# X of the triangular systems by a 32x32 block transposition on VectorE in place of products and turns on TensorE

## The edit

Every block of X^T up to level 4 lies inside a 32x32 block on the diagonal of a tile. After level 0 and after levels 1 to 4, VectorE now writes `xi` as the transposition of `xt` by blocks of 32x32, with the two halves of the tiles exchanged. TensorE's turns of `xt` after level 0 and ScalarE's copy of them go, as do the product for X at levels 1 to 4, ScalarE's interleaved copy `xs` of X^T that fed it, and VectorE's subtraction on `xi`. Level 5 stays as it was; level 6 needs no X.

```diff
--- before.py
+++ after.py
@@ -164,7 +164,7 @@
     "kvt_mm": "k and v turned", "vb_ok": "beta v, token-major", "ktok_ok": "k decayed to the chunk's end",
     "kk_mm": "k k^T", "kq_mm": "k q^T", "lt_ok": "strict triangle, transposed", "at_ok": "decayed k q^T",
     "ks_mm": "k x state", "r_ok": "right side of the triangular system",
-    "xt0_ok": "X^T after level 0", "xtr_mm": "X of it, in the bank", "xi0_ok": "X after level 0",
+    "xt0_ok": "X^T after level 0", "xi0_ok": "X after level 0",
     "olev_ok": "the triangle's part of a level, six per chunk", "z_mm": "O X of a level", "z_ok": "its copy",
     "xz_mm": "X Z and Z^T X^T of a level", "xi_ok": "X of a level, five per chunk", "xt_ok": "X^T of a level, six",
     "vn_mm": "new values", "vn_ok": "their copy", "ds_mm": "state update", "st_ok": "state",
@@ -727,13 +727,6 @@
                     mm = pe.matmul(fb[2][:, h * P:(h + 1) * P], chunk(c, h), state[:, h, :], start=True, stop=True)
                 mm.then_inc(sig["ks_mm"], 1)
 
-            def x_turn(c):
-                pe.wait_ge(sig["xt0_ok"], c + 1)
-                pe.wait_ge(sig["dec_ok"], 2 * c + 1)
-                for h in range(H):
-                    mm = pe.transpose(gb[0][:, x_at(h) * P:(x_at(h) + 1) * P], xt[:, xt_at(h), :], ident)
-                mm.then_inc(sig["xtr_mm"], 1)
-
             def lev_z(lev):
                 def go(c):
                     pe.wait_ge(sig["olev_ok"], 6 * c + lev)
@@ -755,7 +748,7 @@
                             pe.wait_ge(sig["at_ok"], 1)
                     else:
                         pe.wait_ge(sig["xt_ok"], 6 * c + lev - 1)
-                    if lev < NLEV - 1:
+                    if lev == NLEV - 2:
                         for i in range(2):
                             pe.matmul(gb[1][:, P * i:P * i + P], xs[:, i, :], zx[:, i, :], start=True, stop=True)
                     for i in range(2):
@@ -894,7 +887,7 @@
                 steps.setdefault((c, g), []).append(step)
 
             for c in range(NT):
-                for g, step in ((0, rows), (3, kk), ((7, 3, 5, 3)[c], kv_turn), (5, x_turn)):
+                for g, step in ((0, rows), (3, kk), ((7, 3, 5, 3)[c], kv_turn)):
                     put(c, g, step)
                 if c:
                     put(c, 3, k_state)
@@ -1128,10 +1121,6 @@
                 act.activation(by_pair(kd[:, 2, :]), chunk_end(gb[0]), ACT.Exp).then_inc(sig["dec_ok"], 1)
                 act.activation(dec[:, :, :], dec[:, :, :], ACT.Exp).then_inc(sig["dec_ok"], 1)
 
-            def a_x(c):
-                act.wait_ge(sig["xtr_mm"], c + 1)
-                act.copy(xi[:, :, :], four(gb[0])).then_inc(sig["xi0_ok"], 1)
-
             def key_squares(u):
                 act.wait_ge(sig["q_done"], u + 1)
                 act.activation(sq[:, u, :], kv[:, u, :], ACT.Square).then_inc(sig["sq_done"], 1)
@@ -1156,7 +1145,6 @@
                     small_exps()
                 if u == 2 * H - 1:
                     a_rows(0)
-                    a_x(0)
                 if u == 1:
                     evict(G_Q, q_tok)
                 if u == 5:
@@ -1175,8 +1163,8 @@
 
             def a_z(lev):
                 def go(c):
-                    if lev < NLEV - 1:
-                        act.wait_ge(sig["xt0_ok" if lev == 1 else "xt_ok"], c + 1 if lev == 1 else 6 * c + lev - 1)
+                    if lev == NLEV - 2:
+                        act.wait_ge(sig["xt_ok"], 6 * c + lev - 1)
                         act.copy(xs[:, :, :].rearrange("p i (g w b) -> p (i g) w b", w=2, b=1 << lev), interleaved(xt, lev))
                     act.wait_ge(sig["z_mm"], 6 * c + lev)
                     act.copy(zx[:, :, :], gb[0][:, 0:2 * P].rearrange("p (i c) -> p i c", i=2)).then_inc(sig["z_ok"], 1)
@@ -1264,7 +1252,6 @@
             for c in range(NT):
                 if c:
                     put(c, 1, a_rows)
-                    put(c, 5, a_x)
                 for lev in range(1, NLEV):
                     put(c, 4 + 2 * lev, a_z(lev))
                 put(c, 18, a_vn)
@@ -1603,6 +1590,11 @@
                                                   op0=ALU.mult, op1=ALU.mult)
                 return mm
 
+            def x_from_xt(done):
+
+                dve.transpose(xi[:, :, :].rearrange("p (w i) c -> p w i c", w=2),
+                              xt[:, :, :].rearrange("p (w i) c -> p w i c", w=2)[:, ::-1]).then_inc(done, 1)
+
             def v_kk(c):
                 dve.wait_ge(sig["dec_ok"], 2 * c + 1)
                 dve.tensor_tensor(kd[:, 1, :], kd[:, 1, :], gcols[:, c, Q_RK, :], ALU.mult).then_inc(sig["kd1_ok"], 1)
@@ -1617,6 +1609,8 @@
                                        lt[:, :, :].unsqueeze(1).broadcast_to([P, 2, 2, P]),
                                        msk[:, M_LEV0:M_LEV0 + 2, :].unsqueeze(2).broadcast_to([P, 2, 2, P]), ALU.mult))
                 dve.tensor_tensor(xt[:, :, :], tiles(ident), xi[:, :, :], ALU.subtract).then_inc(sig["xt0_ok"], 1)
+                dve.wait_ge(sig["xt0_ok"], c + 1)
+                x_from_xt(sig["xi0_ok"])
                 if c == LAST:
                     dve.wait_ge(sig["kq_mm"], 1)
                     rk_decay(lambda h: at[:, h, :], 2, c, True).then_inc(sig["at_ok"], 1)
@@ -1658,11 +1652,14 @@
             def v_lev(lev):
                 def go(c):
                     dve.wait_ge(sig["xz_mm"], 6 * c + lev)
-                    if lev < NLEV - 1:
+                    if lev == NLEV - 2:
                         v = interleaved(xi, lev)
                         dve.tensor_tensor(v, v, packed(gb[1], lev), ALU.subtract).then_inc(sig["xi_ok"], 1)
                     v = interleaved(xt, lev)
                     dve.tensor_tensor(v, v, packed(gb[2], lev), ALU.subtract).then_inc(sig["xt_ok"], 1)
+                    if lev < NLEV - 2:
+                        dve.wait_ge(sig["xt_ok"], 6 * c + lev)
+                        x_from_xt(sig["xi_ok"])
                 return go
 
             def v_state(c):
```

## The computation

```python
decay = jnp.exp(jnp.where(tril, gc[..., :, None] - gc[..., None, :], -jnp.inf))
L = jnp.where(strict, jnp.einsum('bhncd,bhnsd->bhncs', kb, k) * decay, 0.0)
eye = jnp.eye(C, dtype=f32)
Tm = lax.linalg.triangular_solve(eye + L, jnp.broadcast_to(eye, L.shape),
                                 left_side=True, lower=True)
u = jnp.einsum('bhncs,bhnse->bhnce', Tm, vb)
w = jnp.einsum('bhncs,bhnsd->bhncd', Tm, kb * jnp.exp(gc)[..., None])
...
v_new = u_i - w_i @ S ; S = S * exp(g_last) + (k_i decayed)^T @ v_new
```

## Baseline

| | |
|---|---|
| time, median of 3 runs | 389.12 us (388.72 to 389.22) |
| the profiled execution's own time | 388.03 us |
| its span, slowest core | 386.3 us (all cores 382.2 to 386.3) |
| TensorE matmul busy | 369.7 us, 96% |
| TensorE weight load busy | 249.9 us, 65% |
| VectorE busy | 186.9 us, 48% |
| ScalarE busy | 98.0 us, 25% |
| GpSimd busy | 52.1 us, 13% |
| chain that ended last | TensorE 92%, VectorE 3%, DMA 2%, issue 1%, ScalarE 1% |

### Profiler output for the unedited kernel

The page is one execution under the profiler, slowest core; times in us unless marked ns, Lnnn a source line. Parts: engine busy times, 40 slices in busy tenths (PEclk is TensorE's granted clock), DMA queues, the critical chain, the costliest instruction groups (busy, mean ns, idle before and its releaser), DMA issues.

```text
span 386.3 us, 9466 instructions; the slowest of 8 cores (382.2 to 386.3 us)
## 1 busy us (share of the span) xinstructions
PE 369.7 (96%) x4155; PEld 249.9 (65%) x4155; DVE 186.9 (48%) x466; ACT 98.0 (25%) x231; POOL 52.1 (13%) x68
## 2 busy tenths in 40 slices
PE   4999999999999999999999999999989999999992
PEld 1787777877888887876677766774764444446430
DVE  1748669887545957365422933224411324444202
ACT  3824254333232343212232133310001111011100
POOL 2000001503450314022530222000000000000000
PEclk9799999999999999999999999999999999999996
DMA  7999994818130202076644997448999999999401
GB/s 210 314 338 344 335 343 160 281 48 266 62 109 3 109 2 109 0 215 226 219 171 160 267 328 278 169 160 278 316 341 311 340 338 344 345 346 336 160 0 29
DMA packets 12889, 84.09 MB, mean 218 GB/s; under 512 B 1456, under 2 KB 1968, under 8 KB 3376
## 3 DMA queue, kind: packets, MB, share of 16 engines
q1 hardware_dynamic: 12848, 83.48, 64.4%
HBM read 83.21 MB, written 0.26 MB: 216 GB/s over the span
## 4 chain that ended last, share of the span: by engine, by line
PE 92%; DVE 3%; DMA 2%; issue 1%; ACT 1%; SPq 0%; DVEq 0%; ACTq 0%
PE acc L1048 10%; PE acc L512 8%; PE acc L483 6%; PE acc L485 6%; PE acc L484 6%; PE gb L1052 5%; PE fb L1069 5%; PE acc L515 4%; PE gb L745 4%; PE gb L512 3%; PE gb L762 3%; PE gb L760 3%; PE acc L523 2%; DMA ring<-wstream_in 2%; PE acc L557 2%; PE gb L515 2%
## 5 line engine op out<-in xcount | busy, mean ns | idle before, releaser
L483 PE MATMUL acc<-xg_h,w_h 128*128 128x512 f32 x112 | 47.4, 423 | 0.0
L485 PE MATMUL acc<-xg_h,w_l 128*128 128x512 f32 x112 | 43.9, 392 | 0.0
L484 PE MATMUL acc<-xg_l,w_h 128*128 128x512 f32 x112 | 43.8, 391 | 0.0
L1397 POOL TENSOR_TENSOR olev<-lt,msk 128x256 f32<-128x256 f32 x24 | 21.8, 916 | 119.6 <-DVE lt L1614 68.7
L512 PE MATMUL acc<-ring,xw 128*32 128x256 f32 x448 | 35.3, 386 | 0.0
L1085 ACT CAST w_h<-ring 128x512 fp32r<-128x512 f32 x32 | 19.4, 616 | 52.1 <-PE acc L485 44.0
L1048 PE MATMUL acc<-ring,r 128*32 128x512 f32 x208 | 29.7, 595 | 0.0
L1663 DVE TENSOR_TENSOR xi<-xi,gb 128x256 f32<-128x256 f32 x20 | 8.4, 420 | 39.7 <-PE gb L762 39.7
L485 PEld LDWEIGHTS acc<-xg_h,w_l 128*128 128x128 f32 x112 | 21.0, 188 | 4.8
L483 PEld LDWEIGHTS acc<-xg_h,w_h 128*128 128x128 f32 x112 | 21.2, 189 | 4.0 <-issue 1.0
L484 PEld LDWEIGHTS acc<-xg_l,w_h 128*128 128x128 f32 x112 | 21.2, 189 | 3.1
(11 more groups left out here) (401 smaller groups left out, 734.6 us busy)
## 6 DMA issues: line engine op xcount, KB each, us to landing
ring<-wstream_in SPq DMA_DIRECT2D x55, 1024.0 KB, 9.4
ring_k<-wstream_in SPq DMA_DIRECT2D x6, 1024.0 KB, 10.6
ring_wh<-wstream_in SPq DMA_DIRECT2D x5, 1024.0 KB, 10.9
ring_wl<-wstream_in SPq DMA_DIRECT2D x4, 1024.0 KB, 11.0
ring_rows<-wstream_in SPq DMA_DIRECT2D x4, 1024.0 KB, 10.2
x_in<-xT_in SPq DMA_DIRECT2D x4, 512.0 KB, 9.0
ring<-wstream_in SPq DMA_DIRECT2D x2, 512.0 KB, 9.2
msk<-masks_in SPq DMA_DIRECT2D x1, 832.0 KB, 21.3
```

Of the source, the lines that this page charges most:

```text
L483: pe.matmul(o, wh, xh, start=start, stop=False)
L484: pe.matmul(o, wh, xl, start=False, stop=False)
L485: return pe.matmul(o, wl, xh, start=False, stop=stop)
L1397: pool.tensor_tensor(olev[lev % 2][:, :, :], lt[:, :, :], tiles(msk[:, M_LEV + lev, :], 2), ALU.mult)\
```

## On the chip

Run time stayed within half a per cent, down by 0.47%.

| | before | changed |
|---|---|---|
| median time, same chips | 387.9 us | 386.2 us |
| ratio, 95% interval | | 0.9953 (0.9937 to 0.9969) |
| profiled execution: span of the slowest core | 386.3 us | 386.8 us |
| profiled execution: fastest and slowest core | 382.2 and 386.3 us | 379.5 and 386.8 us |
| granted clock of the cores, lowest and highest mean | 0.984, 0.991 | 0.974, 0.990 |

The kernel got faster by 0.47%, some 1.8 us: about a fifth of the 8.6 us forecast, and 0.3 us inside the slow end of the stated range. In some executions, those of the kernel before included, a few cores stay at a lower granted clock for long (0.81 for 100 us and more in three traces); whole times are compared without these executions, and the times of single cores and chunks without these cores.

What follows compares the result with a forecast made beforehand. TensorE was taken to set the pace across the triangular systems, at a granted clock of 1.0. The terms 8.0 + 1.6 + 0.5 - 1.5 summed to 8.6 us less; it predicted 380.8 us, range 377.5 to 386.5.

Steps and rivals of the forecast that it cites:

- the forecast had 1.5: Subtracted in the sum: some 0.5 us wait after level 1 of the second chunk, 1 us for VectorE's other work.
- TensorE's saving: Levels 1 to 4, four chunks: 16 product groups at 0.50 us, 8.0 us; four groups of turns, 1.6 us.
- ScalarE's copies and the waits around the turns: Dropped copies of X^T and of X after level 0, and short waits around the turns: 0.5 us saved.
- The transposition's length: On VectorE, 20 transpositions of 128x512 float32 at 0.6 us each; at some 2 us, about 400 us.
- Just in time: Between levels: subtraction 0.42, hand-over 0.1, transposition 0.6 us end near 185.4; the next product starts at 185.57.
- the wait after level 1 of the second chunk: Only one slice lies between there, so the next product waits some 0.5 us.
- VectorE's other work: Work on VectorE besides the subtraction and transposition may cost 1 us more in all.
- The clock: Across the triangular systems the granted clock is 1.0.
- The weight stream: It follows consumption and transfers end well before the last products, so later stages should move up whole.

## Looking back

### Why the prediction was wrong: VectorE's queue in the first two chunks, and a fall of the clock behind it

**The main cause.** The change takes products off TensorE and makes the next level wait for a subtraction and a transposition, one after the other, on VectorE. In chunks three and four that is hidden and all of the saving shows, 2.2 and 2.5 us. In the first two chunks VectorE comes late, because its program has other work ahead of it; TensorE waits 6.2 us there in four places (1.6 us in the kernel before), and the saving is gone. With the products gone and X not brought up to date at all, these two chunks took 35.5 and 33.4 us; with the transpositions, where the clock held, 37.6 and 36.4. So X cost 5.1 us there, where the forecast had 1.5. The longest wait, 2.45 us at level 3 of the second chunk, brings a second cost: behind it the granted clock fell to 0.5 on six of eight cores, which makes that chunk 1.4 to 3.1 us longer than on a core whose clock held. The time is the slowest core's, and the slowest cores are among those that fell. Put back at that one level to the product, with the other 15 levels changed, the kernel took 384.5 us beside 386.4 for the full change on the same chip (0.9895 against 0.9946 of the time before), and the second chunk took 35.7 us on all eight cores instead of 36.5 to 39.5.

**TensorE's saving: right.** The forecast took 0.50 us for each of 16 groups and 0.4 us for each of four turns, 9.6 us in all, so 2.4 us a chunk, and 0.5 us for ScalarE's copies and the waits around the turns. Chunks three and four got shorter by 2.2 and 2.5 us. With neither products nor transpositions at levels 1 to 4, the first chunk took 35.5 us against 37.8 with the products, 2.3 us for four groups, and all four chunks together 9.2 us less than before. In these chunks, where TensorE is the limit at a granted clock of 1.0, a removed group was worth about the distance between two starts (0.55 us) and not the sum of four records of 0.27 us.

**The transposition's length: a little low.** 0.6 us was taken from a 0.49 us scaling and a 1.11 us subtraction; it took 0.71 us. The Trainium skill (VectorE: DVE Perf Modes, "The three transpose paths") says that VectorE transposes in blocks of 32x32 and doesn't turn a full 128x128; the change keeps to blocks of that size, up to level 4, and no run here tests more. Its length alone isn't the fault: with it unchanged, but 8 of 12 tap operations on q left out ahead of it, the wait at level 3 fell from 2.45 to 0.62 us and the clock stayed at 1.0.

**"Just in time": the step that failed.** The prediction measured the slack at one level, in the third chunk: VectorE had been idle for 2.35 us, started 0.04 us after the products ended, and X would be ready about when it was due. It then put the wait after level 1 of the second chunk at 0.5 us and everything that VectorE's other work might cost at 1 us. But that level is not the pattern of the first two chunks. At level 2 of the first chunk, VectorE began the subtraction 0.8 us after the products ended already in the kernel before, behind three operations of 0.68 us (at 100.87 against 100.05 us); in the changed kernel it was 1.25 us (100.91 against 99.66). At level 3 of the second chunk the kernel before had no slack left at all. The products of that level, VectorE's work on X and the first product of the next level, core 3, in the kernel before:

```profile
143.37 0.61 PE L762 MATMUL gb<-xt,zx 128*128 128x128 f32 x4
...
145.45 0.41 DVE L1663 TENSOR_TENSOR xi<-xi,gb 128x256 f32<-128x256 f32 x1
...
146.00 0.68 PE L745 MATMUL gb<-xi,olev 128*128 128x128 f32 x4 [0.63 <-DVE xi L1663]
```

and in the changed kernel:

```profile
142.43 0.63 PE L755 MATMUL gb<-xt,zx 128*128 128x128 f32 x4
...
145.60 0.41 DVE L1659 TENSOR_TENSOR xt<-xt,gb 128x256 f32<-128x256 f32 x1
146.04 0.71 DVE L1595 STREAM_TRANSPOSE xi<-xt 128x512 f32<-128x512 f32 x1
...
146.90 0.68 PE L738 MATMUL gb<-xi,olev 128*128 128x128 f32 x4 [2.44 <-DVE xi L1595]
```

X was ready 0.41 us after VectorE began; now it is ready 0.44 + 0.71 us after. And TensorE, with less to do, gets there earlier while VectorE doesn't: it ran out of work 0.08 us before VectorE began, and now 1.14 us before. Where VectorE sets the pace, time taken off TensorE only lengthens its wait. The forecast of the wait after level 1 of the second chunk, 0.5 us, had the right place and measured 1.1 us. The one behind level 0 wasn't seen at all: the transposition stands ahead of the last tap and silu work of the keys and values, which TensorE needed next. Counted from the chunk's start, that work ended 0.7 us later than before and TensorE came for it 0.8 us earlier, and it waited 1.4 us.

**The clock: not in the sum.** The prediction read a granted clock of 1.0 in these stages and kept it in its sum, with no term for what a long wait does to it. The clock's cost was read from the second chunk: 36.4 us on the two cores whose clock held, 37.9 to 39.6 us on the rest. That the wait brings this fall is shown by two different ways of shortening it, to 1.0 us with the product put back and to 0.6 us with taps left out: both left every core at 1.0 there.

**The weight stream: right for the most part.** From the first product of new values in the last chunk to the end of the span, a core whose clock held took 131.5 us against 131.8 before. Over all eight cores that stretch took 131.3 us in the mean before, and 132.0 and 131.4 us in the two traces of the changed kernel, late falls of the clock included. With products and transpositions both gone, the kernel took 380.8 us in one execution, 7.5 us below the fastest of the kernel before next to it.

**What adds up.** From the first chunk's start to the last chunk's new values, every core of the kernel before took 172.1 us, within 0.2. Without products and without transpositions at levels 1 to 4 it was 162.9 us, 9.2 less. In the changed kernel the two cores whose clock held took 168.0 us, so bringing X up to date took 5.1 back and 4.0 us are left; five others took 169.4 to 171.1 us, and core 5 took 171.9, with another 0.8 us lost in its third chunk. From these 4.0 us down to the measured 1.8 it is mostly the clock, which differs by core: the median core went from 384.6 to 381.7 us on one chip, the median time, that of the slowest of eight, only from 388.6 to 386.4. Part of that is a second, later fall: in the two traces of the changed kernel the three slowest cores (386.0 to 386.8 us) all fell again, between 288 and 292 us, behind waits of 1.9 to 2.2 us at the turn of the residual, and took 133.5 to 134.6 us from the last new values to the end, the other 13 cores 130.2 to 132.5.

**The number.** The sum as written gives 389.1 less 8.6, 380.5 us, and not 380.8. That the 386.2 us measured lie 0.3 us inside the range is luck: the kernel before took 387.9 us beside it and not the 389.1 that the forecast started from, and no term of the forecast led there.

**What stays open.** Why three of 16 cores with the same wait of 2.44 to 2.46 us kept their clock, in two traces of the changed kernel, isn't explained by any run. The later fall isn't either. It stands behind waits of 1.9 to 2.3 us, but cores with waits of 1.9, 2.1 and 2.6 us at the same place kept their clock. With the second chunk's fall gone, a quarter of the cores still had a mean clock below 0.9835 (1% before). Whether the change itself lengthens these late waits isn't shown (up to 1.6 us in the one trace of the kernel before, up to 2.2 us in two of the changed kernel): no run took them away.

### What to carry to other kernels

Work moved to an engine that is half idle is free only where its queue is empty at that moment: read the slack at every repetition of the step, by when the receiving engine starts after its data is ready and by what stands ahead of it in program order. Give TensorE's longest single wait its own line in the sum, since behind it the clock can halve for some microseconds, and the slowest of eight cores sets the time. Where a change gains in some repetitions and loses in others, make it only where it gains: with the levels of the last two chunks alone changed, the kernel took 384.0 us in one execution, beside 388.3 to 390.8 for the kernel before; the full change, beside 387.9, took 386.2.

### What the runs showed of the hardware

- Behind a wait of 2.45 us of TensorE, between stretches in which it was busy throughout, the granted clock fell to 0.50 on six and seven of eight cores, in two traces; on the other three of these 16 cores it stayed at 1.00 behind the same wait. Waits of 1.4 us and less in these two chunks showed no fall on any core in any of the eight traces.
- Later, at 277 to 292 us, the clock fell behind waits of 1.9 to 2.3 us on some cores and held behind 1.9 to 2.6 us on others. So the length of a wait alone didn't tell which core would fall.
- The fall comes behind the wait, when TensorE is busy again. In the second chunk it lasted about 3.5 us on most cores and about 7 us on the rest (core 5: 0.57 from 148 to 156 us), and it lengthened the chunk by 1.3 to 1.5 us or by 3.1 us.
- A 32x32 transposition of 128x512 float32, with the halves of the tiles exchanged, took 711 ns on VectorE, with hardly any spread over 20 of them (711 to 714), between a one-source scaling (490 ns) and the 1,107 ns of a subtraction of the same size.
